# Selection stage: weighing two units behind its transposes; last stage with three buffers and rows three tiles ahead

## The chip, the cores and the metric

The kernel runs on one core of one Trainium2 chip. The metric is the device time of one execution in microseconds; lower is better. Engines are TensorE (PE, its weight loads PEld), VectorE (DVE), ScalarE (ACT), GpSimd (POOL) and SyncE (SP), which here only issues transfers.

## The reference

Two blocks over 2048 rows of 1024 values, float32. The first (a short convolution mixer and a stick-breaking attention) is not touched. The second projects the rows, makes pooled features, selects for each query 256 keys by an index score, attends over them, gates, and multiplies by the output weights. What matters here, cut:

```python
logits = jnp.einsum('bqhd,bsd->bqhs', qib, kf_idx) * (IDX_DIM ** -0.5)
score = jnp.einsum('bqhs,bqh->bqs', jax.nn.relu(logits), wb) * (N_IDX_HEADS ** -0.5)
_, sel = lax.top_k(jnp.where(causal[None], score, -jnp.inf), k_top)
s = jnp.einsum('bqhgd,bqkhd->bqhgk', qg, k_sel) * (HEAD_DIM ** -0.5)
p = jax.nn.softmax(jnp.where(valid, s, -jnp.inf), axis=-1)
o = jnp.einsum('bqhgk,bqkhd->bqhgd', p, v_sel)
attn_out = o * jax.nn.silu(g_attn)
y = jnp.einsum('bse,ed->bsd', jnp.concatenate([pool_out, attn_out], axis=-1), w_out)
x = x + gate[:, None, :] * y
```

## The kernel before

The program is a chain of stages; each is a block in which every engine has its own list of instructions, in program order, and waits on semaphores. Two stages are touched.

**Selection stage** (`phase_select_attend`, about 2305 to 2981.5 us of the trace). The 2048 queries are 16 blocks of 128, taken in the order of the table ORDER (0, 1, 4, 6, 8, 10, 12, 14, 15, 13, 11, 9, 7, 5, 3, 2), so the number of keys grows and shrinks again. Each block has 8 heads, taken in 4 pairs; a pair over a group of up to 512 keys is a *unit*. There are 160 units, numbered from 0; every block has 4, 8, 12 or 16 of them, so each begins at an even number. For each unit `u` PE does:

- `turn_over(u, side)` (L3253): transposes the exponentials of the two heads into a bank of PSUM. It waits until ACT has made the exponential (L2833) and until ACT has copied what the bank held before (L2850, `leave`). There are two banks, one for each head of the pair.
- the scores of `share(u)` (L3231, L3232): products of queries and keys for blocks and pairs further on, into 5 banks. "index" products go to ACT (`rectify`, L2842) and on to DVE (`add_score`, L2966), "attend" products to DVE (`mask`, L2985) and on to ACT (`raise_e`, L2833).
- `weigh(u - 1)` (L3267): multiplies the copied transposes of the unit before with the values, adding up a block's output in `o_ps`. It waits for ACT's copy, and the first one of a block also for `leave_outputs` (L2856), ACT's copy of the previous block's sums out of `o_ps`. `leave` in turn may be three units ahead of `weigh` (P_DEEP = 3).

ACT and DVE also do the search for the 256th key between these steps (`count_signs` L2890, `count_at`, `best_eight` and others), each at a fixed quarter of a fixed pair.

**Last stage** (`phase_out_2`). For each of 16 tiles of 128 rows the mixed features `m` and the gates `g` are loaded (1 MB a tile), multiplied (`split`, L3374), rounded to a high part by ACT (L3367) and a low part by DVE (L3377), and multiplied by the output weights, which are kept as high and low parts too: three matmuls for each of 8 chunks and 2 halves, 48 a tile. `finish` multiplies the result by the gate row (L3385) and adds x (L3388). Tiles 0 and 1 are loaded and split already in the selection stage and are computed together while the last weights are being split (L3413, 96 matmuls); tiles 2 to 15 come one by one (L3424). `m_raw`, `m_hi`, `m_lo` and `acc` have two buffers each. On DVE `split(t + 2)` stands behind `finish(t)`. On SP the rows of tile 2 are loaded behind the gate row, the reads of the reciprocals (`spread`, which wait for a scattered write of 4 KB), x and the last output block.

Of the kernel before, what the change touches and what calls it, by code (L numbers as in the profile page):

```python
# [7 lines left out]
F32 = mybir.dt.float32  # L8
# [4 lines left out]
P = 128  # L13
# [2345 lines left out]
def phase_select_attend(nc, sem, p_t, rot_hi, rot_lo, bit_int, bit_val, half_powers, rank_row, inverse_t, mix_t, ident, space, w_out):  # L2359
# [172 lines left out]
    with ExitStack() as ctx:  # L2532
# [291 lines left out]
        def _(act):  # L2824
# [91 lines left out]
            for u in range(-1, U):  # L2916
# [17 lines left out]
                if first_step(u, 0) and qb:  # L2934
                    leave_outputs(qb - 1)
# [253 lines left out]
        def _(pe):  # L3189
# [81 lines left out]
            for u in range(-1, U):  # L3271
                if u >= 0:
                    turn_over(u, 0)
                    turn_over(u, 1)
                for kind, qb, h, m in share(u):
                    scores(kind, qb, h, m)
                if u < 0:
                    turn_values(0)
                if u >= 0:
                    for chunk in range(1, CHUNKS):  # L3280
                        if values_due(u, chunk):
                            turn_values(chunk)
                if u >= 1:
                    weigh(u - 1)
# [8 lines left out]
def phase_out_2(nc, sem, space, xf, mix_t, p_t, inverse_t, gate_row, out):  # L3293
# [3 lines left out]
    DEEP = 2  # L3297
# [5 lines left out]
    with ExitStack() as ctx:  # L3303
# [3 lines left out]
        y = al.sb("oc_y", [P, DEEP, DM])  # L3307
        gate = al.sb("oc_gate", [P, DM])
        acc = [al.ps(f"oc_acc{j}", [P, DM]) for j in range(DEEP)]
# [9 lines left out]
        o_v = mix_t[POOL:, :].rearrange("(c p) (t n) -> t p c n", p=P, n=P)  # L3319
        block = ctx.enter_context(nc.Block())  # L3320

        @block.sync
        def _(sp):
            with nc.allow_non_contiguous_dma(reason="one value of each query and head"):
                sp.dma_start(inverse_t.rearrange("h q -> q h"), space.inverse[:]).then_inc(inverse_out, 16)
            sp.dma_start(o_v[ORDER[LAST - 1]], space.o_sb[:, (LAST - 1) % 2]).then_inc(o_out[(LAST - 1) % 2], 16)
            sp.dma_start(gate[:], gate_row.partition_broadcast(P)).then_inc(gate_in, 16)
# [7 lines left out]
            for j in range(2):  # L3335
                sp.wait_ge(o_out[j], 16 * (TILES // 2 - 1))
            for t in range(TILES):
                j = t % DEEP
                if t + DEEP < TILES:
                    sp.wait_ge(m_lo_done, t + 1)  # L3340
                    if tiles[t + DEEP] in ORDER[LAST - 1:]:
                        sp.wait_ge(o_out[ORDER.index(tiles[t + DEEP]) % 2], 16 * (TILES // 2))
                    sp.dma_start(m_raw[:, j], m_v[tiles[t + DEEP]]).then_inc(m_in[j], 16)
                    sp.dma_start(g_raw[:, j, 0:HALF], gp_v[tiles[t + DEEP]]).then_inc(m_in[j], 16)
                    sp.dma_start(g_raw[:, j, HALF:], ga_v[tiles[t + DEEP]]).then_inc(m_in[j], 16)
# [24 lines left out]
        def _(dve):  # L3370
            def split(t):
# [5 lines left out]
                nc.vector.tensor_tensor(m_lo[:, j], m_raw[:, j], m_hi[:, j].bitcast(F32), ALU.subtract).then_inc(m_lo_done, 1)  # L3377

            def finish(t, half, cols):
# [5 lines left out]
                nc.vector.tensor_tensor(y[:, j, cols], acc[j][:, cols], gate[:, cols], ALU.mult).then_inc(scaled, 1)  # L3385
# [19 lines left out]
        def _(pe):  # L3405
            pe.wait_ge(m_lo_done, DEEP)
            for k in range(KC):
                pe.wait_ge(w_lo_done, k + 1)
                for t in range(DEEP):
                    for half in range(2):  # L3410
                        cols = slice(half * 512, half * 512 + 512)
                        for n, (w, a) in enumerate(split_pass_list(w_hi, w_lo, m_hi, m_lo)):
                            ins = nc.tensor.matmul(acc[t][:, cols], a[:, t, k, :], w[k][:, cols], start=(k == 0 and n == 0), stop=(k == KC - 1 and n == 2))  # L3413
                        if k == KC - 1:
                            ins.then_inc(product, 1)
            for t in range(DEEP, TILES):
# [110 lines left out]
```

## Time and profile before

| | us |
|---|---|
| median of 3 runs | 3175.3 (3172.29 to 3181.82) |
| the profiled execution | 3174.68 |
| its span | 3172.9 |
| selection stage, from the trace | 2305 to 2981.5 |
| last stage, from the trace | 2981.5 to 3172.9 |

The profile covers one execution. Busy time is the time in which an engine runs an instruction; the granted clock of PE is given as a share of full speed (1.00 is 2.4 GHz, a stretch wholly at 1.2 GHz would show 0.50). A wait is put down to the instruction that ended it. In a timeline each row has its start, its length, the engine, the line and what is written from what, and in brackets the idle time of the engine ahead of it and what ended that.

### The profile page before, as it was taken

Reading aid. Unit: us, or ns where it says so; the run is one execution under the profiler, and the core shown is the slowest. Engines: PE = TensorE matmul, PEld = TensorE weight load, DVE = VectorE, ACT = ScalarE, POOL = GpSimd, SP = SyncE. Lnnn points to the kernel's source line nnn. Section 1 sums busy time; section 2 is a strip of 40 time slices with the busy share of each in tenths; the row PEclk is TensorE's granted clock in tenths of the full one; section 3 lists DMA queues with packets and bytes.
Section 4 is the critical chain, followed back from the end, with each engine's and each line's share of the span. In section 5 each row is a group of like instructions: output and inputs, shape, how many; then the busy total and the mean of one; then the engine's idle time right before and its main releaser. Section 6 shows DMA issues by size and latency. Waiting matters only on the chain. (4 is left out here: it accounts for less than half of the span.)

```text
span 3172.9 us, 48254 instructions
## 1 busy us (share of the span) xinstructions
PE 2989.6 (94%) x17460; PEld 2372.0 (75%) x17460; DVE 2225.3 (70%) x3248; ACT 1622.5 (51%) x2947; POOL 264.1 (8%) x633
## 2 busy tenths in 40 slices
PE   6999999999999998999999999999977889998899
PEld 5888788888777776777777777888756667776687
DVE  8888877753577757888878555534278988878543
ACT  5343422232545436777769523211278889888500
POOL 0000000000000000110100000000022333332100
PEclk8999999999999999999999999999989999999899
DMA  4434422245657432111126333323551111111765
GB/s 120 121 107 125 146 67 71 81 142 152 169 173 242 156 136 81 32 29 53 45 74 205 98 126 119 101 95 108 154 111 41 24 31 28 25 38 38 177 182 156
DMA packets 377861, 331.48 MB, mean 104 GB/s; under 512 B 100988, under 2 KB 331900, under 8 KB 371472
## 3 DMA queue, kind: packets, MB, share of 16 engines
q1 hardware_dynamic: 371784, 293.40, 32.4%
q0 software_dynamic: 5120, 34.67, 2.8%
q8 instruction: 142, 2.33, 0.3%
q14 instruction: 95, 0.78, 0.1%
q10 hardware_dynamic: 720, 0.31, 0.0%
HBM read 211.26 MB, written 107.10 MB: 100 GB/s over the span
## 5 line engine op out<-in xcount | busy, mean ns | idle before, releaser
L629 PE MATMUL p_oa_acc<-s_h_a_hi,s_mx_w_hi 128*128 128x512 f32 x768 | 302.0, 393 | 13.3 <-DVE s_h_a_lo L418 9.4
L323 ACT ACTIVATE s_mx_w_hi<-s_mx_raw 128x512 fp32r<-128x512 f32 x224 | 139.0, 629 | 319.5 <-PE p_oa_acc L629 255.7
L629 PE MATMUL p_oa_acc<-s_h_a_hi,s_mx_w_lo 128*128 128x512 f32 x768 | 300.5, 391 | 0.0
L629 PE MATMUL p_oa_acc<-s_h_a_lo,s_mx_w_hi 128*128 128x512 f32 x768 | 300.4, 391 | 0.0
L1598 DVE TENSOR_TENSOR_SCAN s_st_prod<-s_st_soft,s_st_prod 128x512 f32<-128x512 f32 x192 | 234.4, 1267 | 16.0 <-ACT s_st_soft L1525 16.0
L1525 ACT ACTIVATE s_st_soft<-p_st_z 128x512 f32<-128x512 f32 (+3 forms) x320 | 153.6, 534 | 112.1 <-PE p_st_z L1650 112.1
L3253 PE MATMUL p_sa_turn<-s_ident,s_sa_arg 128*128 128x128 f32 x1088 | 166.6, 290 | 45.3 <-ACT s_sa_prob L2850 28.8
L2345 PE MATMUL p_pr_ps<-s_h_hi,s_pr_w_hi 128*128 128x512 f32 (+1 forms) x712 | 195.4, 395 | 2.0 <-PEq L1712 1.2
L460 DVE TENSOR_TENSOR s_mx_w_lo<-s_mx_raw,s_mx_w_hi 128x512 fp32r<-128x512 f32 x224 | 153.5, 685 | 55.6 <-ACT s_mx_w_hi L323 54.1
L2345 PE MATMUL p_pr_ps<-s_h_lo,s_pr_w_hi 128*128 128x512 f32 (+1 forms) x712 | 191.5, 389 | 0.0
L2345 PE MATMUL p_pr_ps<-s_h_hi,s_pr_w_lo 128*128 128x512 f32 (+1 forms) x712 | 191.4, 389 | 0.0
L2833 ACT ACTIVATE s_sa_arg<-s_sa_arg,s_sa_low_top 128x128 f32<-128x128 f32 (+15 forms) x128 | 155.1, 1213 | 57.6 <-DVE s_sa_low_top L2985 57.2
L2227 DVE TENSOR_TENSOR s_pr_w_lo<-s_pr_raw,s_pr_w_hi 128x1024 fp32r<-128x1024 f32 (+1 forms) x22 | 26.5, 1204 | 224.1 <-ACT s_pr_w_hi L2168 224.1
L3253 PEld LDWEIGHTS p_sa_turn<-s_ident,s_sa_arg 128*128 128x128 f32 x1088 | 121.2, 145 | 83.4 <-issue 59.1
L629 PEld LDWEIGHTS p_oa_acc<-s_h_a_hi,s_mx_w_hi 128*128 128x128 f32 x768 | 145.2, 189 | 45.4 <-issue 15.8
L2842 ACT ACTIVATE s_sa_relu<-p_sa_pr 128x512 f32<-128x512 f32 (+3 forms) x304 | 154.4, 561 | 28.9 <-PE p_sa_pr L3232 14.4
L629 PEld LDWEIGHTS p_oa_acc<-s_h_a_hi,s_mx_w_lo 128*128 128x128 f32 x768 | 145.2, 189 | 30.6
L629 PEld LDWEIGHTS p_oa_acc<-s_h_a_lo,s_mx_w_hi 128*128 128x128 f32 x768 | 145.4, 189 | 29.9
L2966 DVE SCALAR_TENSOR_TENSOR s_sa_score<-s_sa_relu,s_sa_w_idx,s_sa_score 128x1024 f32<-128x1024 f32 (+7 forms) x154 | 153.7, 1021 | 16.1 <-ACT s_sa_relu L2842 15.1
L3267 PE MATMUL p_sa_o_sum<-s_sa_prob,s_sa_v_nat 128*64 128x128 f32 x2176 | 161.0, 289 | 3.6 <-ACT s_sa_o L2856 3.6
L3267 PEld LDWEIGHTS p_sa_o_sum<-s_sa_prob,s_sa_v_nat 128*64 128x64 f32 x2176 | 121.2, 141 | 55.1 <-issue 46.4
L2850 ACT ACTIVATE s_sa_prob<-p_sa_turn 128x512 f32<-128x512 f32 (+3 forms) x320 | 153.2, 535 | 12.6 <-PE p_sa_turn L3253 12.6
(392 smaller groups left out, 7412.4 us busy)
## 6 DMA issues: line engine op xcount, KB each, us to landing
s_mx_raw<-in_w_in_a SPq DMA_DIRECT2D x128, 256.0 KB, 3.8
s_pb_ada<-in_w_ada SPq DMA_DIRECT2D x16, 768.0 KB, 4.3
s_pr_raw<-in_w_in SPq DMA_DIRECT2D x21, 512.0 KB, 3.7
s_pr_work<-s_pr_stage SPq DMA_DIRECT2D x38, 256.0 KB, 4.0
d_rot_hi<-s_pr_rot POOLq DMA_DIRECT2D x9, 1024.0 KB, 4.3
d_rot_lo<-s_pr_stage POOLq DMA_DIRECT2D x9, 1024.0 KB, 6.2
d_y_t<-s_mx_y SPq DMA_DIRECT2D x16, 512.0 KB, 5.6
s_oa_y_raw<-d_y_t SPq DMA_DIRECT2D x16, 512.0 KB, 4.7
```

Source lines behind the costliest of these rows:

```text
L323: nc.scalar.activation(w_hi[:, m], raw[g % 2][:, m], ACT.Copy).then_inc(hi_done, 1)
L460: nc.vector.tensor_tensor(w_lo[:, m], raw[g % 2][:, m], w_hi[:, m].bitcast(F32), ALU.subtract).then_inc(lo_done, 1)
L629: ins = nc.tensor.matmul(bank, w[:, m, k, :], a[:, m, k, :], start=(k == 0 and n == 0), stop=(k == KH - 1 and n == 2))
L1525: nc.scalar.activation(soft[:, u % DEEP, s, 0:n], z[u % 2 * 2 + s][:, 0:n], ACT.Sigmoid, scale=-SCALE).then_inc(softened, 1)
L1598: nc.vector.tensor_tensor_scan(prod[:, b, s, 0:n][:, ::-1], back, back, carry, ALU.mult, ALU.bypass).then_inc(multiplied, 1)
L2345: ins = nc.tensor.matmul(ps[b % 2][0:cols, t * 512:(t + 1) * 512], w[b % 2][:, k, 0:cols], a[:, k, t * 512:(t + 1) * 512], start=(k == 0 a ...
L2833: nc.scalar.activation(row, row, ACT.Exp, scale=-1.0, bias=low_top[:, s % DEEP, side, len(parts(qb)) - 1:len(parts(qb))], accum_out=total[ ...
L2842: nc.scalar.activation(relu[:, a % R_DEEP, half:half + n], pr[p % BANKS][:, 0:n], ACT.Relu).then_inc(relu_done, 1)
L2850: nc.scalar.activation(prob[:, u % P_DEEP, side, 0:w], turn[turn_of["prob", u, side] % 2][:, 0:w], ACT.Copy).then_inc(p_ready, 1)
L2966: ins = nc.vector.scalar_tensor_tensor(s, relu[:, a % R_DEEP, 0:n], w, s, ALU.mult, ALU.add)
L3253: ins = nc.tensor.transpose(turn[i % 2][:, c:c + P], arg[:, s % DEEP, side, at + c:at + c + P], ident[:])
L3267: ins = nc.tensor.matmul(o_ps[side * HD:side * HD + HD, pair * P:pair * P + P], v_nat[:, (at + c) // P, kv * HD:kv * HD + HD], prob[:, u % ...
```

## The change

Selection stage: PE weighs two units behind instead of one. In an odd unit `weigh(u - 2)` comes first, in an even one it comes last, so that the weighings of an even and an odd unit stand side by side behind the even unit's scores. ACT's `leave_outputs` moves one unit down. Last stage: a third buffer for the high part, the low part and the sums. The rows of tiles 2 and 3 are loaded at the start, ahead of the gate row; `split(2)` stands ahead of the last output block and of `finish(0)`, and `split(t + 3)` behind `finish(t)`. The raw rows keep two buffers.

```diff
-                if first_step(u, 0) and qb:
-                    leave_outputs(qb - 1)
+                if u and first_step(u - 1, 0) and block_of(u - 1):
+                    leave_outputs(block_of(u - 1) - 1)
...
             for u in range(-1, U):
+                if u >= 2 and u % 2:
+                    weigh(u - 2)
                 if u >= 0:
                     turn_over(u, 0)
                     turn_over(u, 1)
...
-                if u >= 1:
-                    weigh(u - 1)
+                if u >= 2 and u % 2 == 0:
+                    weigh(u - 2)
+            weigh(U - 2)
             weigh(U - 1)
...
-    DEEP = 2
+    DEEP, SPLIT = 2, 3
...
+        third_hi = al.sb("oc_third_hi", [P, KC, P], F32R)
+        third_lo = al.sb("oc_third_lo", [P, KC, P], F32R)
-        acc = [al.ps(f"oc_acc{j}", [P, DM]) for j in range(DEEP)]
+        acc = [al.ps(f"oc_acc{j}", [P, DM]) for j in range(SPLIT)]
...
+            def load_rows(t):
+                j = t % DEEP
+                sp.wait_ge(m_lo_done, t - DEEP + 1)
+                if tiles[t] in ORDER[LAST - 1:]:
+                    sp.wait_ge(o_out[ORDER.index(tiles[t]) % 2], 16 * (TILES // 2))
+                sp.dma_start(m_raw[:, j], m_v[tiles[t]]).then_inc(m_in[j], 16)
...
+            for j in range(2):
+                sp.wait_ge(o_out[j], 16 * (TILES // 2 - 1))
+            for t in range(DEEP, 2 * DEEP):
+                load_rows(t)
             sp.dma_start(gate[:], gate_row.partition_broadcast(P)).then_inc(gate_in, 16)
...
+                if 2 * DEEP <= t + SPLIT < TILES:
+                    load_rows(t + SPLIT)
...
-                act.wait_ge(product, 2 * (t - DEEP) + 2)
-                nc.scalar.activation(m_hi[:, j], m_raw[:, j], ACT.Copy).then_inc(m_hi_done, 1)
+                if t >= SPLIT:
+                    act.wait_ge(product, 2 * (t - SPLIT) + 2)
+                nc.scalar.activation(hi_of[t % SPLIT], m_raw[:, j], ACT.Copy).then_inc(m_hi_done, 1)
...
+            split(DEEP)
             dve.wait_ge(spread_in, 32 * TILES)
...
                 finish(t, 0, slice(0, DM))
-                if t + DEEP < TILES:
-                    split(t + DEEP)
+                if t + SPLIT < TILES:
+                    split(t + SPLIT)
...
-                pe.wait_ge(scaled, t - DEEP + 1)
+                if t >= SPLIT:
+                    pe.wait_ge(scaled, t - SPLIT + 1)
```

The order on PE at units 119 and 120 (block 10, second and third unit groups of its keys) before; `sa_turn` is the bank of transposes, `sa_pr` a bank of scores, `sa_o_sum` the output sums `o_ps`:

```order
L3253 MATMUL p_sa_turn<-s_ident,s_sa_arg 128x128 x8
L3231 MATMUL p_sa_pr<-s_sa_ki_qi_q 128x256
...
L3232 MATMUL p_sa_pr<-s_sa_k_lo,s_sa_ki_qi_q 128x512
L3267 MATMUL p_sa_o_sum<-s_sa_prob,s_sa_v_nat 64x128 x8
L3253 MATMUL p_sa_turn<-s_ident,s_sa_arg 128x128 x8
L3231 MATMUL p_sa_pr<-s_sa_k_hi,s_sa_ki_qi_q 128x256
...
L3232 MATMUL p_sa_pr<-s_sa_k_lo,s_sa_ki_qi_q 128x512
L3267 MATMUL p_sa_o_sum<-s_sa_prob,s_sa_v_nat 64x128 x8
```

and at the same two units now:

```order
L3253 MATMUL p_sa_turn<-s_ident,s_sa_arg 128x128 x8
L3231 MATMUL p_sa_pr<-s_sa_ki_qi_q 128x256
...
L3232 MATMUL p_sa_pr<-s_sa_k_lo,s_sa_ki_qi_q 128x512
L3253 MATMUL p_sa_turn<-s_ident,s_sa_arg 128x128 x8
L3231 MATMUL p_sa_pr<-s_sa_k_hi,s_sa_ki_qi_q 128x256
...
L3232 MATMUL p_sa_pr<-s_sa_k_lo,s_sa_ki_qi_q 128x512
L3267 MATMUL p_sa_o_sum<-s_sa_prob,s_sa_v_nat 64x128 x16
```

The weighing between the odd unit's scores and the even unit's transposes is gone; two weighings stand behind the even unit's scores.

SP at the start of the last stage before (`oc_m_raw` and `oc_g_raw` are a tile's rows, `sa_spread` the reciprocals):

```order
L3325 DMA d_inverse_t<-s_sa_inverse 128x8x1
L3326 DMA d_mix_t<-s_sa_o 128x4x128
L3327 DMA s_oc_gate<-d_mod_row 128x1024
L3330 DMA s_sa_spread<-d_inverse_t 64x4x128 x2
L3332 DMA s_oc_x<-d_xf 128x1024 x2
L3334 DMA d_mix_t<-s_sa_o 128x4x128
L3343 DMA s_oc_m_raw<-d_mix_t 128x8x128
```

and now:

```order
L3340 DMA d_inverse_t<-s_sa_inverse 128x8x1
L3341 DMA d_mix_t<-s_sa_o 128x4x128
L3335 DMA s_oc_m_raw<-d_mix_t 128x8x128
L3336 DMA s_oc_g_raw<-d_p_t 128x4x128
L3337 DMA s_oc_g_raw<-d_p_t 128x4x128
L3335 DMA s_oc_m_raw<-d_mix_t 128x8x128
L3336 DMA s_oc_g_raw<-d_p_t 128x4x128
L3337 DMA s_oc_g_raw<-d_p_t 128x4x128
L3346 DMA s_oc_gate<-d_mod_row 128x1024
L3349 DMA s_sa_spread<-d_inverse_t 64x4x128 x2
```

The rows of two tiles come third, where one tile's rows came behind everything else.

DVE in the same place before:

```order
L3394 TENSOR_TENSOR s_sa_o<-p_sa_o_sum,s_sa_spread 128x512
L3385 TENSOR_TENSOR s_oc_y<-p_oc_acc,s_oc_gate 128x1024
L3388 TENSOR_TENSOR s_oc_y<-s_oc_y,s_oc_x 128x1024
L3374 TENSOR_TENSOR s_oc_m_raw<-s_oc_m_raw,s_oc_g_raw 128x1024
L3377 TENSOR_TENSOR s_oc_m_lo<-s_oc_m_raw,s_oc_m_hi 128x1024
```

and now:

```order
L3387 TENSOR_TENSOR s_oc_m_raw<-s_oc_m_raw,s_oc_g_raw 128x1024
L3390 TENSOR_TENSOR s_oc_third_lo<-s_oc_m_raw,s_oc_third_hi 128x1024
L3408 TENSOR_TENSOR s_sa_o<-p_sa_o_sum,s_sa_spread 128x512
L3398 TENSOR_TENSOR s_oc_y<-p_oc_acc,s_oc_gate 128x1024
L3401 TENSOR_TENSOR s_oc_y<-s_oc_y,s_oc_x 128x1024
```

The split of tile 2 has moved from behind the finish of tile 0 to ahead of the last output block.

## Rows read from the trace of the kernel before

**Rows 1.** The page, part 1: busy time of each engine.
```profile
PE 2989.6 (94%) x17460; PEld 2372.0 (75%) x17460; DVE 2225.3 (70%) x3248; ACT 1622.5 (51%) x2947; POOL 264.1 (8%) x633
```
**Rows 2.** Windows of the selection stage: PE, PEld, DVE, ACT, POOL, clock, DMA.
```profile
2305.00:2600.00 295.00, 238.33 (x1527) 183.94 (x1527) 244.91 (x493) 241.90 (x520) 77.02 (x171) 0.90 0.23 50
2600.00:2830.00 230.00, 222.39 (x1879) 173.52 (x1879) 203.79 (x405) 206.41 (x359) 77.92 (x206) 1.00 0.15 32
2830.00:2981.50 151.50, 128.30 (x1110) 100.85 (x1105) 109.62 (x295) 116.83 (x257) 43.53 (x124) 0.94 0.29 76
```
**Rows 3.** Waits in 2305 to 2982: total us, times, longest.
```profile
DVE s_sa_arg L2985 <- PE p_sa_pr L3232: 62.4, 70, 3.6
...
PE p_sa_turn L3253 <- ACT s_sa_prob L2850: 28.8, 37, 2.5
...
PE p_sa_pr L3231 <- DVE s_sa_low_top L2985: 23.3, 13, 4.2
...
PE p_sa_pr L3231 <- ACT s_sa_relu L2842: 14.8, 10, 2.9
...
PE p_sa_turn L3253 <- ACT s_sa_arg L2833: 9.1, 9, 2.6
...
PE p_sa_turn L3253 <- ACT s_sa_v_nat L2900: 6.2, 4, 2.4
...
PE p_sa_o_sum L3267 <- ACT s_sa_o L2856: 3.6, 5, 1.2
```
**Rows 4.** The chain that ended last: start, us, what.
```profile
3007.76 1.24 DVE s_oc_m_lo L3377
...
3009.04 158.47 PE p_oc_acc L3424 x672
```
**Rows 5.** Timeline of PE between tiles 1 and 2.
```profile
3003.81 0.39 PE L3413 MATMUL p_oc_acc<-s_oc_w_k,s_oc_m_hi 128*128 128x512 f32 x1
...
3009.04 0.80 PE L3424 MATMUL p_oc_acc<-s_oc_w_ki,s_oc_m_hi 128*128 128x512 f32 x1 [4.84 <-DVE s_oc_m_lo L3377]
...
3009.63 0.63 PE L3424 MATMUL p_oc_acc<-s_oc_w_ki,s_oc_m_lo 128*128 128x512 f32 x1
```
**Rows 6.** Windows of tiles 2 and 3, columns as in rows 2.
```profile
3009.04:3022.70 13.66, 13.66 (x48) 11.03 (x49) 4.76 (x4) 1.06 (x1) 0.00 (x0) 0.80 0.80 242
3022.70:3033.90 11.20, 11.20 (x51) 9.05 (x50) 4.81 (x4) 1.06 (x1) 0.00 (x0) 1.00 0.64 187
```
**Rows 7.** Timeline of DVE in the last stage.
```profile
2987.19 2.35 DVE L3392 TENSOR_TENSOR s_oc_w_k<-s_oc_w_raw,s_oc_w_arg 128x1024 fp32r<-128x1024 f32 x2
...
3002.95 1.22 DVE L3385 TENSOR_TENSOR s_oc_y<-p_oc_acc,s_oc_gate 128x1024 f32<-128x1024 f32 x1 [5.89 <-PE p_oc_acc L3413]
...
3005.35 1.22 DVE L3374 TENSOR_TENSOR s_oc_m_raw<-s_oc_m_raw,s_oc_g_raw 128x1024 f32<-128x1024 f32 x1
3007.76 1.23 DVE L3377 TENSOR_TENSOR s_oc_m_lo<-s_oc_m_raw,s_oc_m_hi 128x1024 fp32r<-128x1024 f32 x1 [1.19 <-ACT s_oc_m_hi L3367]
...
3013.85 1.22 DVE L3374 TENSOR_TENSOR s_oc_m_raw<-s_oc_m_raw,s_oc_g_raw 128x1024 f32<-128x1024 f32 x1 [2.47 <-DMA s_oc_g_raw<-d_p_t]
...
3022.97 1.23 DVE L3385 TENSOR_TENSOR s_oc_y<-p_oc_acc,s_oc_gate 128x1024 f32<-128x1024 f32 x1 [5.48 <-PE p_oc_acc L3424]
...
3034.09 1.23 DVE L3385 TENSOR_TENSOR s_oc_y<-p_oc_acc,s_oc_gate 128x1024 f32<-128x1024 f32 x1 [5.08 <-PE p_oc_acc L3424]
```
**Rows 8.** DMA issues of 2981 to 3005: times, KB each, us to landing.
```profile
s_oc_gate<-d_mod_row SPq DMA_DIRECT2D x1, 512.0 KB, 11.2
```
**Rows 9.** Timeline of SP: issues of the gate row and of tile 4's rows.
```profile
2982.58 0.50 SPq L3327 DMA_DIRECT2D s_oc_gate<-d_mod_row  x1
...
3006.33 0.78 SPq L3343 DMA_DIRECT2D s_oc_m_raw<-d_mix_t  x1
```
**Rows 10.** Timeline of PE around unit 120.
```profile
2833.82 1.09 PE L3253 MATMUL p_sa_turn<-s_ident,s_sa_arg 128*128 128x128 f32 x8
...
2837.41 1.09 PE L3267 MATMUL p_sa_o_sum<-s_sa_prob,s_sa_v_nat 128*64 128x128 f32 x16
2841.05 1.94 PE L3253 MATMUL p_sa_turn<-s_ident,s_sa_arg 128*128 128x128 f32 x8 [2.55 <-ACT s_sa_prob L2850]
```

More of the change, by code:

```diff
@@ L3319, in phase_out_2 @@
         o_v = mix_t[POOL:, :].rearrange("(c p) (t n) -> t p c n", p=P, n=P)
+        hi_of, lo_of = (m_hi[:, 0], m_hi[:, 1], third_hi[:]), (m_lo[:, 0], m_lo[:, 1], third_lo[:])
         block = ctx.enter_context(nc.Block())
@@ L3323, in _ @@
         def _(sp):
+            def load_rows(t):
[4 more added lines that the diff above has]
+                sp.dma_start(m_raw[:, j], m_v[tiles[t]]).then_inc(m_in[j], 16)
+                sp.dma_start(g_raw[:, j, 0:HALF], gp_v[tiles[t]]).then_inc(m_in[j], 16)
+                sp.dma_start(g_raw[:, j, HALF:], ga_v[tiles[t]]).then_inc(m_in[j], 16)
             with nc.allow_non_contiguous_dma(reason="one value of each query and head"):
@@ L3334, in _ @@
             sp.dma_start(o_v[ORDER[LAST]], space.o_sb[:, LAST % 2]).then_inc(o_out[LAST % 2], 16)
-            for j in range(2):
-                sp.wait_ge(o_out[j], 16 * (TILES // 2 - 1))
             for t in range(TILES):
                 j = t % DEEP
-                if t + DEEP < TILES:
[L3340 to L3345, printed above, removed]
+                if 2 * DEEP <= t + SPLIT < TILES:
+                    load_rows(t + SPLIT)
                 if t < LAST:
@@ L3376, in split @@
                 dve.wait_ge(m_hi_done, t + 1)
-                nc.vector.tensor_tensor(m_lo[:, j], m_raw[:, j], m_hi[:, j].bitcast(F32), ALU.subtract).then_inc(m_lo_done, 1)
+                nc.vector.tensor_tensor(lo_of[t % SPLIT], m_raw[:, j], hi_of[t % SPLIT].bitcast(F32), ALU.subtract).then_inc(m_lo_done, 1)
             def finish(t, half, cols):
@@ L3384, in finish @@
                     dve.wait_ge(y_out[j], 16 * (t // DEEP))
-                nc.vector.tensor_tensor(y[:, j, cols], acc[j][:, cols], gate[:, cols], ALU.mult).then_inc(scaled, 1)
+                nc.vector.tensor_tensor(y[:, j, cols], acc[t % SPLIT][:, cols], gate[:, cols], ALU.mult).then_inc(scaled, 1)
                 dve.wait_ge(scaled, nth + 1)
@@ L3398, in _ @@
                 finish(t, 0, slice(0, DM))
-                if t + DEEP < TILES:
-                    split(t + DEEP)
+                if t + SPLIT < TILES:
+                    split(t + SPLIT)
             for half in range(2):
@@ L3411, in _ @@
                         cols = slice(half * 512, half * 512 + 512)
-                        for n, (w, a) in enumerate(split_pass_list(w_hi, w_lo, m_hi, m_lo)):
-                            ins = nc.tensor.matmul(acc[t][:, cols], a[:, t, k, :], w[k][:, cols], start=(k == 0 and n == 0), stop=(k == KC - 1 and n == 2))
+                        for n, (w, a) in enumerate(split_pass_list(w_hi, w_lo, hi_of, lo_of)):
+                            ins = nc.tensor.matmul(acc[t][:, cols], a[t][:, k, :], w[k][:, cols], start=(k == 0 and n == 0), stop=(k == KC - 1 and n == 2))
                         if k == KC - 1:
@@ L3422, in _ @@
                     for k in range(KC):
-                        for n, (w, a) in enumerate(split_pass_list(w_hi, w_lo, m_hi, m_lo)):
-                            ins = nc.tensor.matmul(acc[j][:, cols], a[:, j, k, :], w[k][:, cols], start=(k == 0 and n == 0), stop=(k == KC - 1 and n == 2))
+                        for n, (w, a) in enumerate(split_pass_list(w_hi, w_lo, hi_of, lo_of)):
+                            ins = nc.tensor.matmul(acc[t % SPLIT][:, cols], a[t % SPLIT][:, k, :], w[k][:, cols], start=(k == 0 and n == 0), stop=(k == KC - 1 and n == 2))
                     ins.then_inc(product, 1)
```

## The prediction

> **What bounds the kernel now.** I read the page's busy shares first. TensorE is busy 94% of the span, so most of the time is not to be had by reordering [rows 1]. The windows then tell where it is not saturated: the change touches the selection stage (2305 to 2981.5 us) and the last stage (2981.5 to the end). In the selection stage three stretches differ [rows 2]. From 2600 to 2830 PE is busy 222.4 of 230 us at full clock: it is the bound there. Before that (238.3 of 295 us, granted clock 0.90) and after it (128.3 of 151.5 us, clock 0.94), PE, DVE and ACT each have idle time, and the stage runs at the pace of a loop: scores on PE, mask on DVE, exponential on ACT, transposes on PE, copy on ACT. The waits of PE name what ends its idle time [rows 3]: transposes for ACT's copies (28.8 us) and exponentials (9.1), scores for a bank that DVE (23.3) or ACT (14.8) frees, 6.2 for the copy of the values. Only 3.6 us in 5 waits belong to the weighing (L3267), all for the copy of the previous block's output sums (`leave_outputs`, L2856). A wait of the weighing for the probabilities it reads does not occur at all: one unit of distance was already enough.
>
> In the last stage the chain of waits is nearly all PE, with one hole: after L3413 it leaves PE, goes through DVE, ACT and DVE, and comes back at 3009.04 [rows 4].
>
> **The change, part by part: last stage.** Today tile 2 can be split only after tile 0 is finished, since there are two buffers and `split(2)` stands behind `finish(0)` on DVE. The last L3413 starts at 3003.81; at full clock a tile of 48 matmuls takes 11.12 us [rows 7], 0.23 us each, so the next would start at 3004.04. It starts at 3009.04 [rows 5]. That is 5.0 us of idle PE. Then the tile itself is slow: its first matmuls last 630 ns, not 390, and the window holding it has a granted clock of 0.80 against 1.00 in the next [rows 5, 6]. From 3009.04 to the moment DVE sees the product is 13.93 us; a tile at full clock takes 11.12 us (3022.97 to 3034.09 at DVE) [rows 7]. Counting ends against ends (last L3413 ends at 3004.20, plus 11.12 gives 3015.32, against 3022.97 now) the two together are 7.6 us, with 0.06 us taken off for the semaphore.
>
> With the change tile 2 has its own third buffers, in SBUF and PSUM, and its split comes directly behind the last split of the weights, which ends at 2989.54 [rows 7]. It then waits for its rows. Their six transfers now stand third on SP, at about 2982.6, where the gate row's stood, ahead of that row, of the `spread` reads and of x. The gate's transfer shows what this queue is like then: it took 11.2 us to land behind the scattered 4 KB of reciprocals, so perhaps nothing lands before 2982.6 + 11.2 = 2993.8 [rows 8, 9]. The two tiles are 2 MB. In the present kernel one tile's three transfers issued from 3006.33 on are all in when DVE starts at 3013.85, 7.5 us for 1 MB [rows 7, 9]; at the 242 GB/s of the busiest window here 1 MB would take 4.3 us [rows 6]. If tile 2 gets going only when the gate used to be in, it lands between 2998.1 and 3001.3. I take 2999, since the 7.5 us also hold a store and a load of x. Multiply 1.22, ACT copy 1.06, subtract 1.23 and the small gaps between them span 3.65 us (3005.35 to 3009.00) [rows 7]: done at 3002.7, against a need at 3004.04. At the late end it would be 0.9 us late, which costs 0.9 of the 5.0 us. If instead the loads flow while the scatter trickles, they are in long before.
>
> What is late next: `spread`, gate and x now queue behind those 2 MB. The write-out of the last output block and `finish(0)` may come 1 to 4 us later. `finish(0)` today starts at 3002.95 and the following split ends at 3009.00 [rows 7]; tile 3 is needed only at 3015.2, so 6 us of delay are covered. From then on a tile needs 4.8 us of DVE in 11.12 us [rows 6] and its loads leave at the same point as before. The rows may land as late as 3000.3 without any loss; what comes later costs one for one (rival 4). Term: **-7.6 us**, between -7.6 and about -5 (late rows).
>
> A rule of the Trainium skill speaks against the new place of the loads: DMA: Bandwidth & Descriptors, section Queues, rings and completion order, says that each DMA engine takes the descriptors of one issuing queue in ring order. By it the 2 MB sit behind the scatter and push the 256 KB of `spread` to the back. Rows 8 agree in kind (11.2 us for a load of 512 KB directly behind the scatter); by the rule nothing of the rows lands before the scatter is through.
>
> **The change, part by part: selection stage.** No instruction is added; the 160 weighings (16 matmuls for 512 keys, 1.09 us [rows 10]) move. Write T, S, W for transposes, scores, weighing. Before, PE ran T S W, T S W; now T S (odd), T S W W (even). Measured from T of an odd unit, T and S of the even unit come one W earlier, and nothing but W is later.
>
> (a) The wait for `leave_outputs`. Each block begins at an even unit, so the weighing that needs it comes at the end of unit 2 of the block, with two sets of transposes between. The 3.6 us of PE [rows 3] go: **-3.6 us** at most, and 0 if another wait takes the place; I take -3. ACT's copy moves one unit down, behind a weighing that is issued before that unit's transposes, so it finds its sums ready. In blocks 1 and 14 (one unit per pair) DVE's `divide` now stands in the same unit as ACT's copy and can wait for it: DVE's row of waits for scores is 0.9 us a time on average [rows 3], which I take for each of the two, inside the 3.6.
>
> (b) PE's other waits, 82.2 us in 73 [rows 3]. Going through PE's timeline unit by unit, I found 36 of them (40.5 us) in even units and 37 (41.7 us) in odd ones. In an even unit the W that used to fill the time ahead of the wait now comes after it; in an odd one an additional W fills it. Unit 120 is the clearest even case: W at 2837.41, then 2.55 us of idle until ACT's copy frees the bank at 2841.05 [rows 10]. Now W is not issued ahead, the idle time becomes 3.6 us and the W is paid later, before unit 121. With 1.0 us of W per 512 keys, the W of the 36 even places add up to 26.8 us: lost if all of them count. The 37 odd waits, each filled up to the length of its W, give 18.6 us at best. (c) On the other side S of even units reaches DVE one W earlier, and DVE waits for scores 62.4 us in 70 waits [rows 3]; counted the same way 28.4 us of them are for even units, but where T waits for ACT this earlier start doesn't exist. (b) and (c) have opposite signs and similar size, and the nearest rows (36 against 37 waits, 40.5 against 41.7 us) say they cancel: I take 0, bounds -20 and +20.
>
> The sum goes against the profiled execution, 3174.7 us (span 3172.9, 1.8 around it), 0.6 us under the median of the runs shown, 3175.3: 3174.7 - 7.6 - 3 = 3164.1. **Forecast 3164 us.** 0.3%, about what a measurement can tell from no change, is 9.5 us, so the border of faster is 3165.8, close by.
>
> **Rivals.**
> 1. *Earlier scores decide* (3154). If the loop runs over S of even units, a third to a half of DVE's 28.4 us goes as well, some 10 us. For it: DVE is idle 295 - 244.9 = 50 us before 2600 [rows 2], where PE is not full either. The time: 3164.1 - 10. Against: PE is saturated in the middle third.
> 2. *Even waits cost some* (3171). If a quarter of the 26.8 us is real, 7 us of the gain go. For it: ACT's long counting jobs of three-part blocks stand in the same even unit each time, as in unit 120. That leaves the time within 0.3%.
> 3. *Slower: weighing as filler is lost* (3187). The place is T of an even unit that waits for ACT. If all 26.8 us are paid and the longer holes lower the clock, the stage loses 26.8, less the 3 of (a) and the 7.6 of the last stage: +16.2, 3191 with nothing for the odd side, and 3187 with 4 us of that. The clock's price is in the rows too: eight transposes after unit 120's hole span 1.94 us, those of unit 119, without a hole, 1.09 [rows 10]. The time passes that of before once more than 10.6 of the 26.8 us are real, and by 0.3% once 20 are. The Trainium skill has a rule for it: TensorE: Matmul & The Clock Gate, section HAM oscillation, says that idle stretches put the array back to half rate, so each new long hole is paid twice. The trace agrees at 2841.05. Against it: the odd units win the same thing back.
> 4. *Rows of tile 2 late* (3170). If they land at 3004, the split is done at 3007.7 and a hole of 3.6 us with its slow clock stays: the last stage gives 5.0 - 3.6 = 1.4 us, and 3174.7 - 1.4 - 3 = 3170. For it: the queue. Against it: 3 us more than the worst rate seen.
>
> **How the numbers follow.** Forecast 0.50 (own range 3158 to 3168, two thirds of it under 3165.8), rival 1 0.18, rival 2 0.20, rival 3 0.08, rival 4 0.04. Faster: 0.34 + 0.18 = 0.52. Within: 0.16 + 0.20 + 0.04 = 0.40. Slower: 0.08. The range 3153 to 3173 leaves out rival 3 and the far end of rival 1.
>
> **What would show it.** Last stage: no idle time between the last L3427 and the first L3439 (the new lines), granted clock 1.00 through tile 2, PE's last matmul 7.6 us nearer to the stage's start. Selection: no wait of L3267 for `s_sa_o`; PE's waits at even T longer and at odd T shorter, the total within 10 us of 82.2; stage length 673 us against 676. Wrong would be: a wait of L3439 for `s_oc_third_lo`, a stage shorter by over 10 us (rival 1) or longer at all (rivals 2 and 3).

## The result and the profile after

The changed kernel takes 3183.2 us (median of 16 runs, 3178.42 to 3190.53), against 3175.7 us for the kernel before (16 runs): ratio 1.002, 95% interval 1.0013 to 1.0027. It is slower, by 4 to 9 us, and less than the 0.3% named as the limit of what counts as a change. The forecast was 3164, with a range up to 3173. The profiled execution took 3185.71 us, its span 3183.7 us.

The windows of the changed kernel (columns as in rows 2: length, PE, PEld, DVE, ACT, POOL, clock, DMA share, GB/s), three of the selection stage and then the whole last stage:

```profile
2310.20:2605.00 294.80, 229.05 (x1454) 181.48 (x1453) 239.04 (x480) 234.53 (x507) 73.17 (x161) 0.88 0.23 51
2605.00:2835.00 230.00, 215.51 (x1885) 175.79 (x1885) 203.73 (x406) 207.87 (x360) 77.98 (x209) 1.00 0.13 29
2835.00:3000.10 165.10, 133.36 (x1172) 109.21 (x1170) 115.98 (x307) 123.48 (x269) 45.42 (x130) 0.93 0.29 75
3000.10:3183.70 183.60, 177.99 (x768) 144.11 (x768) 80.24 (x69) 20.63 (x20) 0.00 (x0) 1.00 0.65 179
```

In the first stretch of almost equal length PE is busy 229.1 us, where it was 238.3 [rows 2], at a granted clock of 0.88, where it was 0.90: the selection stage has lost ground. The last stage runs at 1.00 throughout.

Three sums make up the difference of the two spans, 10.8 us. From the first matmul of the last stage to the start of DVE's last product it was 185.8 us and is 178.0: -7.8. From the first transpose of unit 0 to that first matmul the selection stage was 672.4 us and is 685.8: +13.4. The rest, +5.2, lies ahead of the selection stage, in code that is the same; the stage began between 2308.9 and 2316.3 us in the profiles of this study, so this part is scatter, and the medians are the better measure.

**Last stage.** The chain that ended last, in the changed kernel (start, us, what), and PE's timeline at the seam between tile 1 and tile 2:

```profile
3000.26 22.48 PE p_oc_acc L3427 x96
3022.74 155.52 PE p_oc_acc L3439 x672
3178.28 0.70 DVE s_oc_y L3398
```
```profile
3022.35 0.39 PE L3427 MATMUL p_oc_acc<-s_oc_w_k,s_oc_m_hi 128*128 128x512 f32 x1
3022.57 0.39 PE L3439 MATMUL p_oc_acc<-s_oc_w_ki,s_oc_third_hi 128*128 128x512 f32 x1
```

Where the chain went through DVE, ACT and DVE and PE resumed at half rate [rows 4, 5], one matmul now follows the other after 0.22 us, at 390 ns. The 14 tiles take 155.52 us in place of 158.47. DVE's timeline in the changed kernel:

```profile
3015.84 1.23 DVE L3387 TENSOR_TENSOR s_oc_m_raw<-s_oc_m_raw,s_oc_g_raw 128x1024 f32<-128x1024 f32 x1 [7.76 <-DMA s_oc_g_raw<-d_p_t]
3018.26 1.23 DVE L3390 TENSOR_TENSOR s_oc_third_lo<-s_oc_m_raw,s_oc_third_hi 128x1024 fp32r<-128x1024 f32 x1 [1.20 <-ACT s_oc_third_hi L3380]
3023.02 0.69 DVE L3408 TENSOR_TENSOR s_sa_o<-p_sa_o_sum,s_sa_spread 128x512 f32<-128x512 f32 x1 [3.53 <-DMA s_sa_spread<-d_inverse_t]
3023.62 1.22 DVE L3398 TENSOR_TENSOR s_oc_y<-p_oc_acc,s_oc_gate 128x1024 f32<-128x1024 f32 x1
```

The rows of tile 2 are in at 3015.8, 15.6 us into the stage; the split ends at 3019.5, 3.1 us before PE needs it. `spread` is late (3023.0), as forecast, and PE waits for nothing that it delays.

**Selection stage.** Waits in 2300 to 3000 of the changed kernel, columns as in rows 3:

```profile
DVE s_sa_arg L2985 <- PE p_sa_pr L3232: 74.5, 73, 4.2
...
PE p_sa_turn L3253 <- ACT s_sa_prob L2850: 42.9, 40, 3.6
...
PE p_sa_pr L3231 <- DVE s_sa_low_top L2985: 28.3, 21, 4.0
...
PE p_sa_o_sum L3267 <- ACT s_sa_o L2856: 5.8, 6, 1.3
...
DVE s_sa_o L3127 <- ACT s_sa_o L2856: 3.1, 2, 1.6
```

Against rows 3, the transposes' waits for ACT's copies rose from 28.8 to 42.9 us, DVE's waits for scores from 62.4 to 74.5, and the weighing's waits for the copied sums, which were to vanish, from 3.6 to 5.8. Counted through PE's timeline by units, the first of these went from 16.4 to 38.1 us in even units and from 12.4 to 4.8 in odd ones. What an even wait looks like, at the same units 119 and 120 as in rows 10:

```profile
2845.84 1.09 PE L3253 MATMUL p_sa_turn<-s_ident,s_sa_arg 128*128 128x128 f32 x8
...
2848.25 0.50 PE L3231 MATMUL p_sa_pr<-s_sa_k_hi,s_sa_ki_qi_q 128*128 128x512 f32 x1
2848.59 0.39 PE L3232 MATMUL p_sa_pr<-s_sa_k_lo,s_sa_ki_qi_q 128*128 128x512 f32 x1
2852.55 1.94 PE L3253 MATMUL p_sa_turn<-s_ident,s_sa_arg 128*128 128x128 f32 x8 [3.58 <-ACT s_sa_prob L2850]
...
2856.13 3.03 PE L3267 MATMUL p_sa_o_sum<-s_sa_prob,s_sa_v_nat 128*64 128x128 f32 x32
```

The last two scores of unit 119 in the kernel before:

```profile
2836.75 0.50 PE L3231 MATMUL p_sa_pr<-s_sa_k_hi,s_sa_ki_qi_q 128*128 128x512 f32 x1 [0.66 <-DVE s_sa_low_top L2985]
2837.08 0.40 PE L3232 MATMUL p_sa_pr<-s_sa_k_lo,s_sa_ki_qi_q 128*128 128x512 f32 x1
```

The wait was 2.55 us behind a weighing of 1.09 [rows 10]; it is 3.58 with none. PE stands still until ACT frees the bank in either order: from the start of the last score to the next transposes it is 3.97 us before (2837.08 to 2841.05) and 3.96 now (2848.59 to 2852.55), so the weighing that was taken out saved nothing there. From one set of transposes to the next it is 6.71 us, against 7.23 in rows 10; that difference is the wait of 0.66 us for DVE ahead of the last two scores, of which 0.14 is left here. The weighing has moved from ahead of the wait, where it cost nothing, to behind it. There it is also dearer: two weighings together take 3.03 us here, at a granted clock of 0.63, and 1.97 at full clock.

The three buffers of copied transposes (P_DEEP) are not what binds: in neither of the two kernels does a copy L2850 on ACT wait for a weighing.

### The profile page after: what moved, and what is told of

It reads as the page before. It is cut to its first block and busy times, and to the rows that moved or that the text cites. A ratio compares the mean times of both kernels' runs of the same rounds, so it can differ in the third digit from the quotient of the medians.

```text
span 3183.7 us, 48252 instructions
## 1 busy us (share of the span) xinstructions
PE 2979.3 (94%) x17460; PEld 2380.7 (75%) x17460; DVE 2225.4 (70%) x3248; ACT 1623.9 (51%) x2947; POOL 262.8 (8%) x633
## 5 line engine op out<-in xcount | busy, mean ns | idle before, releaser
L629 PE MATMUL p_oa_acc<-s_h_a_hi,s_mx_w_hi 128*128 128x512 f32 x768 | 301.8, 393 | 13.4 <-DVE s_h_a_lo L418 9.4
L3253 PE MATMUL p_sa_turn<-s_ident,s_sa_arg 128*128 128x128 f32 x1088 | 164.0, 288 | 61.2 <-ACT s_sa_prob L2850 42.9
L2850 ACT ACTIVATE s_sa_prob<-p_sa_turn 128x512 f32<-128x512 f32 (+3 forms) x320 | 153.0, 534 | 19.3 <-PE p_sa_turn L3253 16.6
L2345 PEld LDWEIGHTS p_pr_ps<-s_h_hi,s_pr_w_hi 128*128 128x128 f32 (+1 forms) x712 | 132.1, 186 | 36.1 <-issue 6.4
L2985 DVE CUSTOM_DVE_ANT_0 s_sa_arg<-p_sa_pr,s_sa_bias,s_sa_low_top 128x512 f32<-128x512 f32 (+3 forms) x192 | 124.3, 647 | 49.3 <-PE p_sa_pr L3232 32.9
```

Source lines behind the costliest of these rows:

```text
L629: ins = nc.tensor.matmul(bank, w[:, m, k, :], a[:, m, k, :], start=(k == 0 and n == 0), stop=(k == KH - 1 and n == 2))
L2345: ins = nc.tensor.matmul(ps[b % 2][0:cols, t * 512:(t + 1) * 512], w[b % 2][:, k, 0:cols], a[:, k, t * 512:(t + 1) * 512], start=(k == 0 a ...
L2850: nc.scalar.activation(prob[:, u % P_DEEP, side, 0:w], turn[turn_of["prob", u, side] % 2][:, 0:w], ACT.Copy).then_inc(p_ready, 1)
L3253: ins = nc.tensor.transpose(turn[i % 2][:, c:c + P], arg[:, s % DEEP, side, at + c:at + c + P], ident[:])
```

## The experiments

All ratios are to the kernel before on the same chip, with 95% intervals; "us" is the ratio times 3176. "Stage" is the length of the selection stage in the profile, "blocks 6-9" the part of it with units 48 to 111 (the four long blocks, where PE is the bound). In the kernel before these are 672.4 and 226.7. The columns are not equally sharp: with the selection stage of before, the profiles of e1, e11 and e14 have 675.8, 675.6 and 672.5 us for the stage, so a difference under some 3 us in "stage" says nothing, but 226.8 to 226.9 for blocks 6-9.

| kernel | pairs | copy | last stage | ratio | us | stage | blocks 6-9 |
|---|---|---|---|---|---|---|---|
| changed | even held | late | new | 1.002 (1.0013-1.0027) | +6.4 | 685.8 | 227.9 |
| e1 | - | - | new | 0.9979 (0.997-0.9988) | -6.7 | 675.8 | 226.8 |
| e11, as e1 | - | - | new | 0.9969 (0.9957-0.9981) | -9.8 | 675.6 | 226.9 |
| e14, as e1 | - | - | new | 0.9971 (0.996-0.9982) | -9.2 | 672.5 | 226.8 |
| e2 | even held | late | - | 1.0033 (1.002-1.0047) | +10.5 | 686.7 | 227.9 |
| e3 | even held | - | - | 1.0019 (1.0009-1.0029) | +6.0 | 677.5 | 225.5 |
| e15 | even held | - | new | 0.9989 (0.9977-1.0002) | -3.5 | 680.7 | 225.5 |
| e4 | odd held | - | - | 1.0011 (1.0002-1.002) | +3.5 | 677.9 | 226.8 |
| e5 | - | late | - | 1.0172 (1.0158-1.0186) | +54.6 | 724.0 | 246.2 |
| e6 | blocks 6-9 only | - | - | 0.9992 (0.9983-1.0001) | -2.5 | 678.2 | 224.1 |
| e10 | all but 6-9 | - | - | 1.0031 (1.0019-1.0043) | +9.8 | 680.8 | 228.1 |
| e13 | blocks 6-9 only | - | new | 0.9963 (0.9952-0.9974) | -11.8 | 669.5 | 224.1 |

A dash is the way of the kernel before. Not in the table: e7, e8, e9 and e12, below.

**e1, e2: the two halves apart.** e1 has the new last stage and the three edits of the selection stage taken back; e2 is the kernel before with those three made.

> The last stage of the changed kernel with the selection stage of before. Theory (the held weighing): the last stage gives 7.6 to 7.8 us and nothing else moves: 3168 us, ratio 0.9976. Rival (block boundary, the later copy of the output sums): the same, 3168, since that is undone too. Rival (the loss comes with the last stage's new buffers, or from outside the two stages): 3175 or more.

> The selection stage of the changed kernel with the last stage of before. Theory (the held weighing) and the block-boundary rival alike: the stage is 13 us longer, 3189 us, ratio 1.0042; transposes of even units wait about 38 us for ACT's copies. Rival (loss outside the selection stage): under 3180.

The last stage gives 6.7 us (9.8 and 9.2 in e11 and e14), in line with the 7.6 of the forecast. The whole loss sits in the selection stage.

**e3: the pairs without the late copy.** As e2, and:

```diff
-                if u and first_step(u - 1, 0) and block_of(u - 1):
-                    leave_outputs(block_of(u - 1) - 1)
+                if first_step(u, 0) and qb:
+                    leave_outputs(qb - 1)
```

> As e2_select_only, but ACT's copy of the output sums stands where it stood before, one unit earlier. Theory (the held weighing): only the waits for that copy shrink (weighing 5.8 us, DVE 3.1 us in the changed kernel): 1 to 4 us better than e2, so about 3186, and the even transposes wait 35 us or more as before. Rival (block boundary: the copy's later place costs most of the 13 us): 9 us or more better than e2, 3180 or less.

The pairs alone cost 6 us. e2, run on the same chip, is 4.2 us slower in the medians, but the intervals overlap. The waits of e3 (columns as in rows 3):

```profile
DVE s_sa_arg L2985 <- PE p_sa_pr L3232: 62.5, 67, 4.6
...
PE p_sa_turn L3253 <- ACT s_sa_prob L2850: 52.1, 49, 3.6
```

DVE's waits for scores are back at the 62.4 us of rows 3 and no weighing waits for the sums. In e2, with the late copy, these two are 71.8 and 5.8 us, so they belong to the late copy (with the order of before, DVE's waits were 60.1 to 67.6 us in the profiles). The transposes' waits are longer still: they belong to the pairs. The stage's granted clock does not explain the loss: it is 0.95 in e3 and 0.94 before. With the late copy (e2, the changed kernel) it is 0.93.

**e4: the mirror.** Now the odd units' weighings are held for one unit, a block's last excepted, and even and odd stand together behind the odd unit's scores. `held` is the next unit to weigh.

```diff
-                if u >= 1:
-                    weigh(u - 1)
+                if u >= 1 and (u % 2 or first_step(u, 0)):
+                    while held <= u - 1:
+                        weigh(held)
+                        held += 1
```

> The mirror image: weighings of odd units are held for one unit instead of those of even units (except a block's last), so that two stand ahead of an even unit's transposes and none ahead of an odd unit's; ACT's copy of the output sums as before. Theory (the held weighing): the waits move to the odd transposes (30 us or more there, under 8 us at the even ones), and the stage is again longer, by 5 to 13 us: 3181 to 3189; somewhat less than e3 where ACT's counting stands in even units. Rival (only the unit after ACT's counting matters, so that the filler there helps): faster than before, 3170 or less.

It is slower too, by 3.5 us, less than the 5 expected at least. The waits for ACT's copies fell from 16.4 to 10.2 us in even units and rose from 12.4 to 28.7 in odd ones. So it is not the parity: whichever transposes lose the weighing ahead of them lose more than the others gain.

**e5: the late copy alone.** The kernel before with `leave_outputs` one unit later and nothing else.

> Before, with only ACT's copy of the output sums moved one unit down; every weighing stands where it stood, last stage as before. From e2 against e3 (4 us): if the copy's later place costs by itself, 3 to 5 us slower than before, and the weighing's wait for that copy grows from 3.6 us to 8 us or more, since a block's first weighing is not held. Rival (the later copy costs only together with the held weighings, or not at all): within 2 us of before.

It costs 54.6 us, more than ten times the 3 to 5 us that were expected. The waits of PE in 2300 to 3040, then PE and ACT at one of the places:

```profile
PE p_sa_o_sum L3267 <- ACT s_sa_o L2856: 52.3, 15, 5.2
PE p_sa_turn L3253 <- ACT s_sa_prob L2850: 25.2, 29, 2.5
```
```profile
2855.59 1.30 PE L3267 MATMUL p_sa_o_sum<-s_sa_prob,s_sa_v_nat 128*64 128x128 f32 x16 [2.54 <-ACT s_sa_o L2856]
```
```profile
2851.07 1.58 ACT L2833 ACTIVATE s_sa_arg<-s_sa_arg,s_sa_low_top 128x1536 f32<-128x1536 f32 x1 [1.49 <-DVE s_sa_low_top L2985]
...
2854.92 0.62 ACT L2856 ACTIVATE s_sa_o<-p_sa_o_sum 128x512 f32<-128x512 f32 x1
```

Each of the 15 blocks that follow another waits 3.5 us on average. The first weighing stands at the end of the very unit into which the copy has moved, and there ACT must first wait for DVE's mask, do an exponential and three more jobs. 52.3 us of waits, where there were 3.6, stand beside 54.6 us of time. In the changed kernel the weighing comes one unit later and meets only the tail of this.

**e15: the changed kernel with the copy alone put back**, with e14 on the same chip.

> The changed kernel with only the copy of the outputs put back one unit. If the parts add up: last stage -8, pairs +6 to +7, so 1 to 2 us faster than before (0.9994 to 0.9997), and 5 to 6 us slower than e14. If the later copy costs nothing (its price in the other pair of runs was chance): as the changed kernel, 1.002.

> The last stage of the changed kernel with the selection stage of before, the base for the other two: 6 to 10 us faster than before (0.9969 to 0.9981).

0.9989 (0.9977 to 1.0002) against 1.002 (1.0013 to 1.0027) for the changed kernel: the intervals are apart, so the later copy costs some 10 us (the two ratios come from different chips, each to the kernel before on its own). e15 came out better than expected, 3.5 us faster than before and 3.2 us behind e14 in the medians, where 1 to 2 and 5 to 6 were forecast: the pairs cost about 3 us here. DVE's waits for scores are 65.1 us in e15, against 74.5 in the changed kernel. The place in the changed kernel, on PE and on ACT:

```profile
2605.14 1.97 PE L3267 MATMUL p_sa_o_sum<-s_sa_prob,s_sa_v_nat 128*64 128x128 f32 x32 [1.10 <-ACT s_sa_o L2856]
```
```profile
2602.82 1.69 ACT L2833 ACTIVATE s_sa_arg<-s_sa_arg,s_sa_low_top 128x1664 f32<-128x1664 f32 x1 [1.35 <-DVE s_sa_low_top L2985]
...
2604.51 0.57 ACT L2856 ACTIVATE s_sa_o<-p_sa_o_sum 128x512 f32<-128x512 f32 x1
```

The copy is again behind an exponential that waits for DVE. In e3 the same copy ran at 2591.49, and its weighing began at 2596.91, without a wait.

**e6, e10: pairs in the middle or at the ends only.** The condition for weighing is `u % 2 == 0 or block_of(u) not in range(6, 10)` in e6, and `in range(6, 10)` in e10. e7 was a first form of e10 that leaves out the weighing of unit 158, one of 160; it gave 1.0029 (1.0017 to 1.0042).

> Even weighings are held only outside blocks 6 to 9, the four largest, in which PE is saturated; copy of the output sums and last stage as before. Theory (the loss comes from transposes that wait for ACT with nothing in front): PE hardly waits in blocks 6 to 9, so all of e3's loss is still here: ratio 1.0015 to 1.0025, 5 to 7 us slower than before. Rival (a cost per moved weighing, the same everywhere): 64 of 160 units are in blocks 6 to 9, so two fifths of the loss go: 1.0010 to 1.0012.

> The kernel before, with the even units' weighings held one unit in the four long blocks (6 to 9) alone, and in pairs with the odd ones there; elsewhere as before, the copy and the last stage too. Theory P (what the pairs cost, they cost where TensorE waits for the vector and scalar engines): in the four long blocks TensorE has work queued at every turn in either order, so the time is that of before within 0.1% (0 to 2 us). Rival U (each pair costs the same wherever it stands): 64 of the 160 units lie in these blocks, so four tenths of the 6 us that pairs in all units cost, 2 to 3 us slower.

> The kernel before, with the even units' weighings held one unit in all blocks but the four long ones, the last one included; copy and last stage as before. Theory P: the whole price of the pairs, 5 to 8 us slower than before (1.0015 to 1.0025), its waits of the even units' transposes for the scalar engine near 40 us against 16.9. Rival U: six tenths of 6 us, 3 to 4 us.

The whole price is paid at the ends (+9.8, e7 +9.2), more than the rival's 3 to 4 us and more than the 5 to 8 of the theory too. In the middle the pairs cost nothing; blocks 6 to 9 even became 2.6 us shorter (224.1), though PE's waits there went from 7.2 to 12.3 us. These blocks before and in e6 (columns as in rows 2):

```profile
2582.48:2809.20 226.72, 218.84 (x1840) 170.82 (x1838) 201.71 (x402) 203.31 (x349) 75.78 (x197) 1.00 0.13 29
```
```profile
2588.35:2812.45 224.10, 211.56 (x1825) 171.12 (x1824) 200.60 (x399) 202.47 (x348) 75.97 (x197) 1.00 0.13 29
```

PE is busy 7.3 us less for the same products. The time of e6 as a whole, -2.5 us, is not clear of nothing (0.9983 to 1.0001), and its profile is of the slowest of its runs.

**e9, e12: the wait for the copy taken away by the weighing, not by the copy.** e1 with only the first weighing of each block held one unit, the copy where it was (e12 is e9 once more, beside e11):

```diff
-                if u >= 1:
-                    weigh(u - 1)
+                if u >= 1 and (not (first_step(u - 1, 0) and block_of(u - 1))):
+                    while held <= u - 1:
+                        weigh(held)
+                        held += 1
```

> e1_last_only, with only the first weighing of each block (15 of 160) held for one unit, which is the one that waits for ACT's copy of the output sums; that copy stands as before. Theory (a held weighing costs where transposes of the next unit then wait for ACT): 3.6 to 4.8 us of waits go, and at most 15 fillers of up to 1 us are missing: between 3 us faster and 2 us slower than e1_last_only, 3171 to 3176 beside 3173.7. Rival (holding is free at a block's start): 4 us faster than e1_last_only.

> The last kernel plus only the first weighing of each block held one unit, the copy of the outputs where it was. Theory F (a block's first weighing waits for the scalar engine's copy, and one unit more takes that wait away for less than the pairs it makes): 2 to 4 us faster than the last kernel (its wait for s_sa_o, 4.8 us there, gone; about a fifth of the pairs of the changed kernel, so a fifth of their 6 us added). Rival N (what it gained in the first run is chance): within 1 us of it.

e9 gave 0.997 (0.9957 to 0.9982), e12 0.998 (0.9971 to 0.9989), 1.1 us behind e11 in the medians. The wait for the sums (4.8 us in e1, 4.4 in e11) is gone in both, and the transposes' waits for ACT's copies rose from 29.2 us in e11 to 36.3 in e12. The lead of some 3 us that e9 had over e1, measured on different chips, did not come back when both stood on one chip.

**e8: the third buffer without the early rows.** The new last stage with the rows of tiles 2 and 3 loaded where they were, and `split(2)` behind the last output block.

> The last stage of the changed kernel, third buffers included, but the rows of tiles 2 and 3 are loaded at the old place behind the last output block, and tile 2 is split behind that block on DVE; selection as before. Theory of the last stage's sum (the early loads fill the hole): issued at 2997.6, one tile's rows need some 5 us, the split 3.65 us, so tile 2 starts 2 to 3.5 us after tile 1 ends instead of at once and the clock may drop: 3 to 5 us slower than e1_last_only, 3 to 5 us faster than before. Rival (the third buffer alone does it): within 1 us of e1_last_only.

Ratio 0.9998 (0.9988 to 1.0007): no gain, where 3 to 5 us were expected. In its profile the last stage takes 188.4 us, against 190.1 to 191.2 with the last stage of before and 183.4 to 183.9 with the new one. The chain of waits and PE's timeline:

```profile
3005.42 5.17 DMA s_oc_g_raw<-d_p_t
...
3014.31 157.35 PE p_oc_acc L3436 x672
```
```profile
3014.31 0.79 PE L3436 MATMUL p_oc_acc<-s_oc_w_ki,s_oc_third_hi 128*128 128x512 f32 x1 [3.21 <-DVE s_oc_third_lo L3387]
```

With the split free of `finish(0)`, the rows are late next, and 3.2 of the 4.84 us of the hole stay, with the slow matmuls behind it. Alone the third buffer is worth 2 to 3 us of the stage in the profile and nothing that the times could tell; the early rows, with the split ahead of the last output block, make it pay.

**e11 and e13: the best version.** e13 is e1 with the pairs of e6.

> The last stage of the changed kernel with the selection stage of before, once more, as the base of the next one on the same chip: 6 to 8 us faster than before (0.9975 to 0.998).

> The last stage of the changed kernel, with pairs of weighings in blocks 6 to 9 alone and the copy where it was. Theory G (where TensorE is the bound, a pair saves the 0.2 to 0.3 us that its steps between the forms take, and nothing waits): 2 to 3 us faster than e14, 9 to 12 us faster than before (0.9962 to 0.9972); units 48 to 111 in 224 to 225 us against 226.7. Rival N (the 2.5 us were chance): within 1 us of e14.

e13 is the fastest kernel here: 3166.2 us, 0.9963 (0.9952 to 0.9974), faster than both kernels, and 2.9 us ahead of e14 in the medians. The intervals of e13 and e14 overlap, so the times alone don't show this gain; but blocks 6 to 9 took 226.8, 226.9 and 226.8 us in e1, e11 and e14 and 224.1 in e6 and e13.

## Why the prediction was wrong, point by point

**Last stage: right.** -7.6 forecast, -7.8 in the profile, -6.7, -9.8 and -9.2 timed. The queue behind the scatter behaved as forecast in kind: the scattered write was through at 3011.7, and the transfers of tile 2 landed at 3013.7, 3014.6 and 3015.8. The rows came 15.6 us into the stage, against 17.3 taken and 16.4 as the early end of that estimate. Rival 4 did not occur.

**(a) The wait for the copy: wrong in sign.** The forecast let 3.6 us of waits vanish, at worst 0, and took -3. Measured: about +10 (changed kernel against e15), +4 (e2 against e3). The step that failed is "two sets of transposes between": it counted what lies ahead of the weighing on PE, and not what lies ahead of the copy on ACT, an exponential that waits for DVE. Of what the late copy added, DVE's waits for scores are the larger part (65.1 us in e15, 74.5 in the changed kernel; 62.5 in e3, 71.8 in e2), the visible wait of the weighing (5.8) the smaller. And where the wait was really gone (e12) another one took its place, the case that the forecast held to be the worst.

**(b) and (c) "they cancel": they did not.** Forecast 0, measured +6 (e3) and +3 (e15 against e14). This step and (a) both failed; together they turn the forecast gain of 10.6 us into a loss. The argument was symmetry: 36 waits and 40.5 us on one side, 37 and 41.7 on the other. But a weighing put ahead of a wait gains at most the wait that is there, and one taken away from ahead of a wait loses its full length, and makes new waits where there was a little slack. In e3 the even waits for ACT's copies went from 18 to 37 in number, from 16.4 to 45.0 us; in the odd units only 12.4 us were there to gain, and 5.3 of them came (19 waits became 12).

The bounds of the forecast were counted over all of PE's waits, so they are compared with all of them. In odd units these fell from 41.6 to 26.6 us (without the weighing's own): 15.0 us gained, not far under the 18.6 called the best case. In even units they rose from 40.5 to 80.6 us, by 40 us, half as much again as the 26.8 "lost if all of them count". That figure was no bound: the number of even waits went from 36 to 65, since transposes that had no wait before got one when the weighing ahead of them was gone. It was also not summed right. The 36 waits lie in 27 units, and each unit has one weighing ahead of it, that of the unit two before; by this count the places that had a wait could lose 22.5 us. And (c), the earlier scores for DVE, brought nothing: DVE's waits for scores are 62.5 us in e3, as before; the part of even units fell by 4 us and that of odd ones rose by 3.

**Why the time rose less than the waits.** All of PE's waits in the stage together rose from 85.7 to 107.2 us in e3 (+21.5), the time by 6 and the profile's stage by 5.1. The rest of the stage, its length less these waits, fell from 586.7 to 570.3 us: 0.2 us for each of the 80 pairs (it is 586.5 to 590.0 us in e1, e11 and e14, so the sum is good to some 3 us). Paired weighings pack better. PE before, and in the changed kernel:

```profile
2832.79 1.09 PE L3267 MATMUL p_sa_o_sum<-s_sa_prob,s_sa_v_nat 128*64 128x128 f32 x16
```
```profile
2843.94 1.97 PE L3267 MATMUL p_sa_o_sum<-s_sa_prob,s_sa_v_nat 128*64 128x128 f32 x32
```

The next transposes start at 2833.82 [rows 10], 1.03 us later, for one weighing, and at 2845.84 (shown above), 1.90 us later, for two: 0.16 us saved. A change from scores to weighing falls away as well, which is worth some 0.1 us by the starts before the single weighing (0.32 us from the last score to it, 0.23 between scores). Blocks 6 to 9 less their waits took 219.6 us before and 211.8 in e6: 7.8 us for 32 pairs, 0.24 each. At the ends the waits eat this up; where PE is the bound part of it stays.

**The rivals.** Rival 3 named the mechanism and the place, at a chance of 0.08. It put the pairs at 26.8 less 4, or 22.8 us, close to the 21.5 us by which the waits grew in e3; in time they cost 3 to 6, since the packing, which the prediction has at nothing, gives much back. Its second half, a slower clock behind the longer holes, is not seen from the pairs alone (0.95 in e3, 0.94 before). Its 3187 is near the 3183 measured partly by luck: the pairs cost far less than it said, and the late copy, which it took as a gain of 3 us, cost the rest. Rival 2 had about the right size for the pairs (a quarter of 26.8, 7 us) and kept that gain too. With 6 us for the pairs and 7 for the late copy, midway between its 4 and 10, the sum would have been 3174.7 - 7.6 + 6 + 7 = 3180. Rival 1 fell: DVE's waits for scores grew.

What stays open: whether the 10 and the 4 us of the late copy really differ, and by which path its longer waits on DVE become time. The clock may be part of it (0.93 in the changed kernel and in e2, 0.94 in e15, 0.95 in e3), but no run isolates what that costs.

## What to carry to other kernels

Work that fills the time ahead of a wait for another engine is free there and has its full price elsewhere. Moving it is not a zero-sum exchange between two waits: what it can gain is bounded by the wait that exists, what it can lose is its length, also at places that had no wait because the work stood there. Count such moves at every place, not only at the waits that a profile shows, and regroup only where the engine is itself the bound. And when an instruction moves on one engine, list what stands ahead of it there: a copy of 0.6 us behind an exponential cost 54.6 us in one order and some 10 in another.

## What the runs showed of the hardware

SP itself was held up when it issued the loads behind the scattered write. Its timeline in the changed kernel:

```profile
3001.17 0.45 SPq L3335 DMA_DIRECT2D s_oc_m_raw<-d_mix_t  x1
...
3003.65 7.74 SPq L3335 DMA_DIRECT2D s_oc_m_raw<-d_mix_t  x1
3011.43 2.52 SPq L3336 DMA_DIRECT2D s_oc_g_raw<-d_p_t  x1
```

The same form of issue took 0.45 us and, three issues later, 7.74. What this issue has to wait for, the low part of tile 1, was there at 2998.7, so it is the issue itself that took long; it took 7.5 to 8.2 us in every profile with the early rows. So transfers behind it are issued late, not only slow to land: the gate row's issue, now behind those six loads, came 14.4 us into the stage, against 0.9 before (2982.58 [rows 9]).

The same instructions in an untouched part of the program ended up to 7 us apart between profiled executions (the start of the selection stage, 2308.9 to 2316.3 us), while blocks 6 to 9 repeated within 0.2 us wherever their order was that of before. For a difference of some microseconds a stretch that repeats tells more than the span does.
